# The last three expert columns of a PEER encoder: parts gathered and summed half by half, with constant products between

**Trace summary.** One profiled execution on the slowest core, in us unless ns is written; L12 is line 12 of the kernel. 1 busy time (PEld: TensorE's weight loads), 2 busy tenths in 40 slices (PEclk: granted clock), 3 DMA queues, 4 the chain that ended last, 5 costly groups with the idle time before them and its releaser, 6 DMA issues.

```text
span 249.2 us, 3065 instructions; the slowest of 8 cores (247.4 to 249.2 us)
## 1 busy us (share of the span) xinstructions
PE 154.6 (62%) x1178; PEld 89.9 (36%) x1178; DVE 144.3 (58%) x339; ACT 49.0 (20%) x99; POOL 67.9 (27%) x78
## 2 busy tenths in 40 slices
PE   5779999589876997899876250653333333333351
PEld 2258976477655773676443020000000000000010
DVE  0486568794978265523317988865454444435474
ACT  2242250503214032340122003100000000000030
POOL 1488430803308000000002730462333333320000
PEclk9999999979997796899999775555555555555555
DMA  6999999999999999999999999999999999999950
GB/s 176 304 315 330 345 342 333 341 345 337 354 337 339 358 334 335 350 339 344 329 349 337 337 350 316 337 355 338 337 354 330 342 330 335 313 313 346 312 199 21
DMA packets 9104, 79.98 MB, mean 321 GB/s; under 512 B 1017, under 2 KB 1145, under 8 KB 1922
## 3 DMA queue, kind: packets, MB, share of 16 engines
q1 hardware_dynamic: 4176, 46.19, 55.0%
q0 software_dynamic: 4896, 33.56, 39.9%
q10 hardware_dynamic: 18, 0.04, 0.1%
HBM read 79.65 MB, written 0.13 MB: 320 GB/s over the span
## 4 chain that ended last, share of the span: by engine, by line
DMA 31%; PE 28%; DVE 27%; issue 6%; ACT 6%; POOL 1%; POOLq 0%; SPq 0%; DVEq 0%; ACTq 0%
DMA experts<-peer_uv,ids 18%; DMA experts<-peer_uv,late_ids 9%; PE PS L844 7%; PE PS L900 5%; DVE acc L532 4%; DMA packed<-pack 3%; DVE experts L742 3%; PE PS L830 3%; DVE win_lo L538 2%; PE PS L766 2%; PE PS L822 2%; DVE hT_lo L582 2%; PE PS L1034 2%; PE PS L1000 1%; PE PS L963 1%
## 5 line engine op out<-in xcount | busy, mean ns | idle before, releaser
L1034 PE MATMUL PS<-experts,wsel 128*32 128x256 f32 x256 | 34.6, 634 | 61.8 <-DVE wsel L745 60.0
L742 DVE CUSTOM_DVE_ANT_0 experts<-experts,PS 128x1024 f32<-128x1024 f32 x32 | 39.0, 1220 | 30.6 <-DMA experts<-peer_uv,ids 30.5
L362 POOL DMA_INDIRECT experts<-peer_uv,ids x30 | 28.6, 955 | 102.2 <-DVE ids L713 53.4
L1034 PEld LDWEIGHTS PS<-experts,wsel 128*32 128x32 f32 x256 | 6.5, 140 | 89.6 <-DVE wsel L745 87.1
L350 POOL TENSOR_TENSOR win_lo<-slot,win_hi 128x1024 fp32r<-128x1024 f32 x8 | 20.1, 2515 | 34.6 <-ACT win_hi L410 34.5
L844 PE MATMUL PS<-win_hi,hT_hi 128*128 128x512 f32 x48 | 22.7, 474 | 6.7 <-DVE win_lo L538 6.0
L900 PE MATMUL PS<-slot,csilr 128*32 128x256 f32 x256 | 19.7, 463 | 6.3 <-DMA slot<-wmid 6.3
L482 ACT ACTIVATE act_w<-dots 128x1 f32<-128x1 f32 x32 | 6.5, 203 | 80.3 <-DVE dots L742 80.3
L532 DVE SCALAR_TENSOR_TENSOR acc<-slot,csil,acc 128x512 f32<-128x512 f32 x28 | 21.1, 752 | 1.0
L844 PE MATMUL PS<-win_lo,hT_hi 128*128 128x512 f32 x48 | 21.3, 443 | 0.0
L844 PE MATMUL PS<-win_hi,hT_lo 128*128 128x512 f32 x48 | 21.0, 438 | 0.0
(11 more groups left out here) (194 smaller groups left out, 201.8 us busy)
## 6 DMA issues: line engine op xcount, KB each, us to landing
slot<-wmid SPq DMA_DIRECT2D x11, 2048.0 KB, 21.9
slot<-win SPq DMA_DIRECT2D x8, 1280.0 KB, 35.8
slot<-ada SPq DMA_DIRECT2D x4, 2048.0 KB, 32.2
slot<-wmid SPq DMA_DIRECT2D x2, 1024.0 KB, 18.5
hn<-x SPq DMA_DIRECT2D x1, 1024.0 KB, 6.9
skT<-skt SPq DMA_DIRECT2D x1, 512.0 KB, 20.4
experts<-peer_uv,ids POOLq DMA_INDIRECT x30, 24.0
packed<-pack SPq DMA_DIRECT2D x1, 436.0 KB, 8.2
```

The lines of the kernel that those rows point to most:

```text
L362: pool.indirect_dma_start(expert(n), None, peer_uv, bass.IndirectOffsetOnAxis(ap=ids[:, n:n + 1], axis=0))\
L742: dve.tensor_tensor_reduce(out=u, in0=u, in1=PS[:, 2048:3072], scale=1.0, scalar=0.0, op0=ALU.mult, op1=ALU.add, accum_out=dots[:, n:n + 1 ...
L1034: last = mm(quad(2, 0, j), wsel3[:, n, :], expert_v(n)[:, QC * j:QC * j + QC], start=n == 0, stop=n == GATHERS - 1)
```

**Starting point.**

| | before |
|---|---|
| median of 3 runs | 251.51 us |
| profiled execution, its own time | 250.98 us |
| its span (slowest core, core 6) | 249.2 us |
| PE busy | 154.6 us (62%) |
| DVE busy | 144.3 us (58%) |
| ACT busy | 49.0 us (20%) |
| POOL busy | 67.9 us (27%) |
| HBM read | 79.65 MB, 320 GB/s over the span |
| software queue (the gathers) | 33.56 MB, 39.9% of 16 engines |
| share of the chain that ended last | DMA 31%, PE 28%, DVE 27% |

**Computes.**

```python
def chunk(args):
    tc, ic, gc = args
    ug = jnp.take(peer_u, ic, axis=0, mode='clip').astype(jnp.float32)
    act = jax.nn.gelu(jnp.einsum('ced,cd->ce', ug, tc.astype(jnp.float32)), approximate=False)
    vg = jnp.take(peer_v, ic, axis=0, mode='clip').astype(jnp.float32)
    return jnp.einsum('ce,ced->cd', gc * act, vg)
...
x = _layer_norm(DEEPNORM_ALPHA * x + (1.0 + gate2) * ffn, ln2_gain[i], ln2_bias[i])
```

**Change tried.** U of the last three columns (before: two) is gathered ahead of their V. V of the last two is gathered in two halves of 2 KB each; the table's V is laid out on the host so that a half holds 128 of each quad's 256 columns. Earlier columns are summed in one PSUM accumulation, the last three in another, half by half, and DVE scales and adds each half and takes its statistics by itself. In the loop DVE forms the dots of the last three columns one ahead of their selections. PE gets products of constants into an unused bank behind columns 24 to 28 and between the last ones.

```diff
-LATE = 2
+LATE = 3
+SPLIT, HALF = 2, QC // 2
+KEEP = {**{n: (512, 512) for n in range(GATHERS - 8, GATHERS - 4)}, GATHERS - 4: (512,)}
+KEEP_LATE = (((128,), (64,), (64,)), ((), (64,), (192,)))
...
+            quarter_rows = peer_uv.rearrange("e (four d) -> (e four) d", four=4)
...
-            for i in range(LATE):
+            for i in range(LATE - SPLIT):
                 pool.indirect_dma_start(expert_v(GATHERS - LATE + i), None, half_rows,
                                         bass.IndirectOffsetOnAxis(ap=late_ids[:, LATE + i:LATE + i + 1], axis=0))\
-                    .then_inc(in_late_v[i], 16)
+                    .then_inc(in_late_v[0][i], 16)
+            for h in range(2):
+                for i in range(LATE - SPLIT, LATE):
+                    c = (2 + h) * LATE + i
+                    pool.indirect_dma_start(expert_v(GATHERS - LATE + i)[:, D // 2 * h:D // 2 * h + D // 2], None,
+                                            quarter_rows,
+                                            bass.IndirectOffsetOnAxis(ap=late_ids[:, c:c + 1], axis=0))\
+                        .then_inc(in_late_v[h][i], 16)
...
-            link(dve.tensor_scalar(late_ids[:, LATE:2 * LATE], last_ids, 2.0, 1.0, ALU.mult, ALU.add), late_ok)
+            dve.tensor_scalar(late_ids[:, LATE:2 * LATE], last_ids, 2.0, 1.0, ALU.mult, ALU.add)
+            dve.tensor_scalar(late_ids[:, 2 * LATE:3 * LATE], last_ids, 4.0, 2.0, ALU.mult, ALU.add)
+            link(dve.tensor_scalar(late_ids[:, 3 * LATE:4 * LATE], last_ids, 4.0, 3.0, ALU.mult, ALU.add), late_ok)
...
-            dve.wait_ge(pe_gate, 2)
-            link(dve.tensor_scalar(gate2[:, :], bank(3, 0, QC), 1.0, None, ALU.add))
-            link(dve.tensor_scalar(x1[:, :], x1[:, :], ALPHA, None, ALU.mult))
-
-
-            dve.wait_ge(pe_y, GATHERS)
+
+            for n in range(GATHERS - LATE):
+                if n == 4:
+                    dve.wait_ge(pe_gate, 2)
+                    link(dve.tensor_scalar(gate2[:, :], bank(3, 0, QC), 1.0, None, ALU.add))
+                    link(dve.tensor_scalar(x1[:, :], x1[:, :], ALPHA, None, ALU.mult))
+                dot(n)
+                select(n)
+            for n in range(GATHERS - LATE, GATHERS):
+                dot(n)
+                if n > GATHERS - LATE:
+                    select(n - 1)
+            select(GATHERS - 1)
+            dve.wait_ge(pe_y, GATHERS - LATE)
             link(dve.tensor_tensor(hq[:, :], bank(2, 0, QC), gate2[:, :], ALU.mult))
             link(dve.tensor_tensor(x1[:, :], x1[:, :], hq[:, :], ALU.add))
-            quad_statistics(x1[:, :])
+
+            for h in range(2):
+                c = slice(HALF * h, HALF * h + HALF)
+                dve.wait_ge(pe_late, h + 1)
+                link(dve.tensor_tensor(hq[:, c], bank(h, 0, HALF), gate2[:, c], ALU.mult))
+                link(dve.tensor_tensor(x1[:, c], x1[:, c], hq[:, c], ALU.add))
+                link(dve.bn_stats(stat[:, 6 * h:6 * h + 6], x1[:, c]))
+            link(dve.tensor_tensor(halves_own, stat[:, 0:12].unsqueeze(1).to_broadcast([128, NJ, 12]),
+                                   group4.unsqueeze(2).to_broadcast([128, NJ, 12]), ALU.mult), ms_ok)
+            dve.wait_ge(pe_stats, 3)
+            link(dve.bn_aggr(stat[:, 12:14], halves_quads.rearrange("p (a b) -> p a b", b=6)), var_ok)
...
-            for n in range(GATHERS):
+            def keep_at_work(widths):
+
+                for width in widths:
+                    mm(bank(7, 0, width), ident, packed[:, 0:width], start=True, stop=True)
+
+            for n in range(GATHERS - LATE):
                 pe.wait_ge(wsel_ok, n + 1)
...
+                v = expert_v(n).rearrange("p (h j c) -> p h j c", h=2, j=NJ)
                 for j in range(NJ):
-                    last = mm(quad(2, 0, j), wsel3[:, n, :], expert_v(n)[:, QC * j:QC * j + QC],
-                              start=n == 0, stop=n == GATHERS - 1)
+                    last = mm(quad(2, 0, j).rearrange("p (h c) -> p h c", h=2), wsel3[:, n, :], v[:, :, j, :],
+                              start=n == 0, stop=n == GATHERS - LATE - 1)
                 last.then_inc(pe_y, 1)
-            stats_of_quads(3)
+                keep_at_work(KEEP.get(n, ()))
+
+            for h in range(2):
+                for i in range(LATE):
+                    n = GATHERS - LATE + i
+                    pe.wait_ge(wsel_ok, n + 1)
+                    pe.wait_ge(in_late_v[h if i >= LATE - SPLIT else 0][i], 16)
+                    for j in range(NJ):
+                        c0 = D // 2 * h + HALF * j
+                        last = mm(PS[32 * j:32 * j + 32, 512 * h:512 * h + HALF], wsel3[:, n, :],
+                                  expert_v(n)[:, c0:c0 + HALF], start=i == 0, stop=i == LATE - 1)
+                    if i == LATE - 1:
+                        last.then_inc(pe_late, 1)
+                    keep_at_work(KEEP_LATE[h][i])
+            pe.wait_ge(ms_ok, 3)
+            mm(halves_quads, same_token, stat4[:, :], start=True, stop=True).then_inc(pe_stats, 1)
...
-              "peer_uv": np.ascontiguousarray(np.concatenate([peer_u[0], peer_v[0]], 1))}
+              "peer_uv": np.ascontiguousarray(np.concatenate(
+                  [peer_u[0], peer_v[0].reshape(NEXP, NJ, 2, HALF).transpose(0, 2, 1, 3).reshape(NEXP, D)], 1))}
```

More of the change, by code:

```diff
@@ L137, in peer_encoder @@
         rope_cs = new("rope_cs", 192)
-        stat, stat4 = new("stat", 16), new("stat4", 6 * NJ)
+        stat, stat4 = new("stat", 16), new("stat4", 12 * NJ)
         eps = new("eps", 2)
@@ L149, in peer_encoder @@
         key_id, ids, lead = new("key_id", 16), new("ids", 32, i32), new("lead", 2)
-        late_ids = new("late_ids", 2 * LATE, i32)
+        late_ids = new("late_ids", 4 * LATE, i32)
         gate, gsum, dots, act_w = new("gate", 32), new("gsum", 4), new("dots", 32), new("act_w", 32)
@@ L166, in peer_encoder @@
         group4 = group_t[:, :]
-        stat_own, stat_quads = (a.rearrange("p (j b) -> p j b", j=NJ) for a in (stat4[:, :], bank(5, 0, 6 * NJ)))
+        stat_own, stat_quads = (a.rearrange("p (j b) -> p j b", j=NJ) for a in (stat4[:, 0:6 * NJ], bank(5, 0, 6 * NJ)))
+        halves_own = stat4[:, :].rearrange("p (j b) -> p j b", j=NJ)
+        halves_quads = bank(5, 0, 12 * NJ)
         ident = ident_t[:, :]
@@ L231, in peer_encoder @@
         in_expert = [sem(f"in_expert{n}") for n in range(SLOTS)]
-        in_late_v = [sem(f"in_late_v{n}") for n in range(LATE)]
+        in_late_v = [[sem(f"in_late_v{n}_{h}") for n in range(LATE)] for h in range(2)]
         stored = sem("stored")
@@ L260, in peer_encoder @@
             sem("ids_ok"), sem("late_ok"), sem("topv_ok"), sem("gexp_ok"), sem("dot_ok"), sem("gelu_ok"), sem("wsel_ok"), sem("pe_y"))
-        final_ok = sem("final_ok")
+        pe_late, final_ok = sem("pe_late"), sem("final_ok")
         dve_chain, topk_chain, pool_chain = sem("dve_chain"), sem("topk_chain"), sem("pool_chain")
@@ L738, in _, with dot @@
             dve.wait_ge(pe_hrep, 1)
-            for n in range(GATHERS):
+            def dot(n):
                 expert_in(dve, n)
@@ L743, in _, with select @@
                                          op1=ALU.add, accum_out=dots[:, n:n + 1]).then_inc(dot_ok, 1)
+            def select(n):
                 dve.wait_ge(gelu_ok, n + 1)
@@ L1024, in _ @@
             quad_product(GATE2, by_cond, 3, 0, pe_gate, R_GATE2)
-            for n in range(GATHERS):
+            def keep_at_work(widths):
+                for width in widths:
+                    mm(bank(7, 0, width), ident, packed[:, 0:width], start=True, stop=True)
+            for n in range(GATHERS - LATE):
                 pe.wait_ge(wsel_ok, n + 1)
[L1029 to L1032, removed]
+                expert_in(pe, n)
+                v = expert_v(n).rearrange("p (h j c) -> p h j c", h=2, j=NJ)
                 for j in range(NJ):
-                    last = mm(quad(2, 0, j), wsel3[:, n, :], expert_v(n)[:, QC * j:QC * j + QC],
-                              start=n == 0, stop=n == GATHERS - 1)
+                    last = mm(quad(2, 0, j).rearrange("p (h c) -> p h c", h=2), wsel3[:, n, :], v[:, :, j, :],
+                              start=n == 0, stop=n == GATHERS - LATE - 1)
                 last.then_inc(pe_y, 1)
-            stats_of_quads(3)
+                keep_at_work(KEEP.get(n, ()))
[13 more added lines that the diff above has]
+            mm(halves_quads, same_token, stat4[:, :], start=True, stop=True).then_inc(pe_stats, 1)
 def constant_table(core):
```

**Estimate beforehand.** The prediction took DMA, with the work behind the last V's landing, to bound the kernel: 251.5 - 0.5 (product) - 0.4 (DVE) + 0.1 (statistics) - 0.35 (clock) + 0.1 (smaller rows), about 250.4 us, range 249.3 to 251.6.

**Effect.** Run time went up by 1.1%.

| | before | after |
|---|---|---|
| median, 6 runs each | 251.45 us | 253.99 us |
| range | 250.43 to 251.65 | 252.98 to 255.92 |
| profiled execution, its own time | 250.98 us | 253.96 us |
| its span (slowest core) | 249.2 us (core 6) | 252.2 us (core 3) |
| share of DMA, PE, DVE in the chain that ended last | 31%, 28%, 27% | 28%, 32%, 26% |

The ratio is 1.0114, with a 95% interval of 1.009 to 1.0139: the kernel became slower by 2.5 us.

The account below looks back on a forecast made before the run.

Parts of the forecast that it names:

- the last V's landing bounds the end: Expert stage's end: DMA-bound, last V landing at 241.91 us, 0.13 us before its product; only work behind that landing counts.
- the constants only fill gaps from column 24 on: PE from column 24 on: constant products fill its gaps, as PE is three tenths busy there and gets half clock.
- the clock would be full in the tail: Two products left on the path: full clock saves 0.3 to 0.4 us, summed as 0.35, with two chances in three.
- A product of half the columns at 0.65 us instead of 1.11: Last column's product behind the last landing: 128 columns per quad instead of 256, 0.5 us less.
- The four DVE steps 0.4 us shorter: DVE's multiply, add, statistics and spread after the last product, 1.61 us before: three on half the columns, 0.4 us less.
- The wider statistics product under 0.1 us: Chain behind the DVE steps: statistics product 48 columns wide for 24, adding under 0.1 us, summed as 0.1.
- Up to 0.4 us from smaller rows: Gathers of 2 KB rows replacing 4 KB: last piece may land up to 0.4 us later, summed as 0.1.
- The way to slower: Clock stays half: two 512-wide constants cost 3.5 to 4 us a column, PE late, 252.8 us; chance of slower 0.11.

**Why the prediction missed.**

The main cause of the slowdown from 251.45 to 253.99 us: constant products that stand between the last six half products of PE, in a row that now sets the end. On the slowest core they take 2.59 us ahead of the last product. With them alone taken out the kernel took 250.79 us; with them as the only constants left it took 253.66 us.

The forecast was 250.4 us, by less work behind the last landing. Below, a late column is one of the last three, whose V is gathered apart from its U; a half product is PE's work on half the columns of one V. Point by point:

- That the last V's landing bounds the end, and only the work behind it counts. This step failed. It held before on the core that ended last, where the last V landed 0.13 us ahead of its product. The change holds back the V of three columns, not of two, so from the first late landing on PE has the work of three columns to do, in six half products. In the changed kernel they and the constants start on the slowest core when the first late V is there (240.15 us), and PE works for 6.1 us without a gap, while the DMA engines are all but idle from 242 us on. With no constants at all the six still took 3.26 us in a row on the slowest core, where before PE had two products of 1.1 us with a wait ahead of each. So PE had become the limit there.
- That the constants only fill gaps from column 24 on. This is the step that cost the sign. The forecast priced the ones behind columns 24 to 28 and put the ones between the last products at nothing, though each stands in PE's order ahead of the next real product. Four of them, 64 to 128 columns wide, took 0.62 to 0.73 us each at half clock.
- That the clock would be full in the tail with two chances in three, worth 0.35 us. Wrong on seven of eight cores: the constants behind columns 24 to 28 did raise the clock (from 0.50 to 0.81 on the slowest core), but PE then stood idle for 1.2 to 4.3 us until the first late V had landed or, on two cores, DVE had its selection matrix ready, and the clock was back at 0.50 on all but core 5 before the row was over. With that gap filled by three more constant products the clock stayed at 0.81 to 1.00 and the kernel took 251.82 us. So the fallen clock is worth about 2.2 us of the result, because it stretches the row with the constants in it. These 2.2 us and the 3.2 us of taking the constants out overlap and don't add up.
  The Trainium skill, page "TensorE: Matmul & The Clock Gate", section "Loop structure matters more than you think", says that a long wait for DMA ahead of matmuls makes PE run cold. The slowest core agrees: its clock went from 0.81 to 0.50 between 240 and 241 us, behind an idle stretch of 2.75 us. Core 5 doesn't: it stayed at 1.00 behind one of 2.58 us.
- A product of half the columns at 0.65 us instead of 1.11. The size was right: 0.66 us alone, 0.59 behind another. (The matmuls of 379 ns that it was estimated from belong to another product of the same shape.) That it stands behind the last landing was wrong, as said.
- The four DVE steps 0.4 us shorter. Right: 1.24 us instead of 1.61.
- The wider statistics product under 0.1 us. Right for the product, 0.68 us instead of 0.64; the aggregation behind it, which the forecast left out, took 0.39 us instead of 0.28.
- Up to 0.4 us from smaller rows. No trace shows a late landing: on the slowest core the DMA share was 0.12 between 241 and 242 us and 0.02 after, and before the change the last V landed at 241.91 us. It wasn't measured by itself.
- The way to slower, PE late by the 512-wide constants of columns 24 to 28 (252.8 us). The direction came true by other constants. The price of 3.5 to 4 us for two of them was right at half clock, 3.8 us behind column 24 on the slowest core; from column 25 on the clock was 0.81 there, and two took 2.4 us. They ended at 237.5 us, 2.75 us ahead of the first late product, and with them taken out alone the kernel still took 253.66 us.

Without any constants the kernel took 250.37 us (ratio 0.9961, interval 0.9938 to 0.9984), 1.0 us less than before, where the terms of the forecast other than the clock add up to 0.7 us. That this is near is in part luck: 0.5 us of it was to come from a shorter product behind the last landing, and on the slowest core no landing but PE's row released the end. In one execution of each, the last product ended 0.6 us earlier over the mean of the cores (241.6 against 242.2 us), and the steps behind it are 0.2 us shorter (0.37 less on DVE, 0.15 more for the statistics). Why the last product ended earlier stays open, as the third late column, the halves and the moved DVE steps were not run apart. The constants turned this gain of 1 us into a loss of 2.5.

**What to carry to other kernels.**

A filler that is to keep an engine's clock up stands in that engine's order: put it where the engine waits, and price it as real work wherever the next real instruction may already be ready. When the last transfers are cut into pieces, ask again what sets the end: many short products behind one landing can make the engine the limit although the transfers finish early. A clock raised early can be lost again while the engine stands idle ahead of the stretch that needs it, as on seven of eight cores here. Of what was run, leaving the filler out was best: the kernel without any of it had the lowest time, 250.37 us. No run filled the gap and left the row of products bare.

**What the runs showed of the hardware.**

The granted clock of a core that PE keeps busy isn't always full. With PE's gap ahead of the first late product filled by three more constant products, cores 2 to 7 stood at 0.81 from about 226 us to the end of the row of last products, and cores 0 and 1 at 1.00 from 230 us at the latest, in one execution of one program; the row of products and constants took 4.1 us at 0.81 and 3.6 at 1.00, and 6.0 at 0.50 in the kernel whose only constants were those in the row. The Trainium skill, page "TensorE: Matmul & The Clock Gate", section "Seeing it yourself", states a current limiter that takes a whole die to 13/16 of the clock when three of its cores run dense matmuls. The value agrees with the 0.81; that a whole die goes down together doesn't agree here, as cores 0 and 1 kept 1.00 beside cores 2 and 3.

Making a constant product narrower saved little: at half clock one of 64 columns took 0.62 us in the row and one of 128 columns 0.73 us.
